# Old states transposed by 32x32 blocks on VectorE instead of on TensorE

## The edit

The old states are loaded twice. The natural copy goes into one of three buffers (hs), in which it is decayed, added to and stored in place. A second copy is loaded as blocks of 32x32 in transposed order of blocks, 32 loads per half group on ScalarE's queue, into hq; VectorE's transpose, which works on 32x32 blocks, completes the transposition in place. The products with C take two pairs at once (256 columns), in two rounds per group, placed ahead of the pairs; each pair keeps the transpose of its own result. Banks of PSUM are dealt out anew, and two small tables and rstd share memory with other tiles.

```diff
@@ -92,15 +92,16 @@
     if first:
-        head = (x(1) + [("dtend", 0)] + x(2, 3) + [("dtab", 0)] + x(4)
-                + [("bc", 0), ("decay", 0)] + x(5) + [("clamp", 0)])
-        tail = [("unit", "z", 0), ("exps", 0), ("ssd1", 0), ("unit", "z", 1), ("mask", 0), ("stack", 0)]
+        head = (x(1) + [("dtend", 0)] + x(2, 3) + [("flip", 0), ("dtab", 0)] + x(4)
+                + [("bc", 0), ("decay", 0), ("old", 0)] + x(5) + [("clamp", 0)])
+        tail = [("unit", "z", 0), ("exps", 0), ("ssd1", 0), ("unit", "z", 1), ("mask", 0), ("stack", 0),
+                ("flip", 1), ("ssd3", 0), ("pair", 0), ("old", 1)]
     else:
-        head = (x(0, 1) + [("norm", 0)] + x(2) + [("lows", 0)] + x(3) + [("bc", 0)] + x(4) + OUT8[:5] + [("decay", 0), ("clamp", 0)]
-                + OUT8[5:6] + [("exps", 0)] + OUT8[6:] + [("mask", 0)] + x(5))
-        tail = [("unit", "z", 0), ("ssd1", 0), ("unit", "z", 1)]
-    return head + tail + [("ssd3", 0), ("pair", 0), ("unit", "z", 2), ("last", 0), ("pair", 1), ("unit", "z", 3),
-                          ("pair", 2), ("pair", 3)]
+        head = (x(0, 1) + [("norm", 0)] + x(2) + [("lows", 0)] + x(3) + [("flip", 0), ("bc", 0)] + x(4) + [("old", 0)]
+                + OUT8[:5] + [("decay", 0), ("clamp", 0)]
+                + OUT8[5:6] + [("exps", 0)] + OUT8[6:] + [("mask", 0)] + x(5) + [("flip", 1)])
+        tail = [("unit", "z", 0), ("old", 1), ("ssd1", 0), ("unit", "z", 1), ("ssd3", 0), ("pair", 0)]
+    return head + tail + [("unit", "z", 2), ("last", 0), ("pair", 1), ("unit", "z", 3), ("pair", 2), ("pair", 3)]
 
...
@@ -251,18 +252,16 @@
         hfin = s1("hfin", [P, 4, P])
-        h0 = [s1(f"h0_{i}", [P, NB, P]) for i in range(2)]
-        hn = [s1(f"hn_{i}", [P, NB, P]) for i in range(2)]
-        h0t = s1("h0t", [P, NB, P])
+        hs = [s1(f"hs_{i}", [P, NB, P]) for i in range(3)]
+        hq = s1("hq", [P, NB, 2 * P])
         yoffs = s1("yoffs", [P, P + NS])
-        yo = s1("yo", [P, P])
+        yo = s1("yo", [P, 4 * P])
         c_own_mem = s1("c_own", [P, 2 * (P + LB)])
         c_own = c_own_mem[:].rearrange("p (h w) -> p h w", h=2)[:, :, 0:P].rearrange("p h (b w) -> p h b w", b=4)
         weighed = hfin[0:NS].rearrange("p q n -> p (q n)")
         hcol = s1("hcol", [P, N_KC, HPG])
         gcol = s1("gcol", [P, K_X + 1, 6])
-        gnrm = s1("gnrm", [P, 4])
-        gd = s1("gd", [P, 4])
+        gnrm, gd = c_own_mem[:, 2 * P:2 * P + 4], c_own_mem[:, 2 * P + 4:2 * P + 8]
         ssm.close()
@@ -307,8 +306,10 @@
         CHUNK_OF = (0, 0, 1, 1, 2)
-        HN_BANKS = (7, 2)
-        YOFF_BANKS = (3, 3, 1, 3)
+        HN_BANKS, LAST_BANKS = ((7, 2), (7, 2), (4, 5), (7, 2)), (4, 5)
+        YOFF_BANKS, YD_BANKS, OLD_BANKS = (3, 3, 1, 3), (6, 6, 0, 6), (3, 5)
+        HS_OF = (0, 1, 2, 0)
+        Q = P // 4
         N_CONSTS, DVE_LINKS = 8, {"ssm": 36, "sc": 8, "mix": 4, "ffn": 8, "ple": 4}
...
@@ -700,11 +706,12 @@
 
-            def load_pair(g, q):
-
-                row = (HPG * g + 2 * q) * HD
-                act.dma_start(h0[q % 2][:], ins["state_ssm"][0].rearrange("b h p n -> (h p) b n")[at(row, P)]
-                              ).then_inc(h0_loaded[q % 2], 16)
+            def load_rows(g, j):
+
+                row = (HPG * g + 2 * j) * HD
+                wait(act, hs_stored[HS_OF[j]], 16 * hs_uses(g, j))
+                act.dma_start(hs[HS_OF[j]][:], ins["state_ssm"][0].rearrange("b h p n -> (h p) b n")[at(row, P)]
+                              ).then_inc(hs_loaded[HS_OF[j]], 16)
 
@@ -721,6 +728,16 @@
                         end_hi(seg, it, 10 + AHEAD)
+
+            def load_blocks(g, r, parts):
+
+                wait(act, yo_done, 2 * g + r)
+                for part in parts:
+                    b, c = part // 4, part % 4
+                    rows = ins["state_ssm"][0, b].rearrange("h p n -> (h p) n")[at(2 * g + r, 1, 2 * P)]
+                    act.dma_start(hq[c * Q:(c + 1) * Q, b, :].rearrange("i (m n) -> i m n", n=Q),
+                                  rows.rearrange("(m i) n -> i m n", i=Q)[:, :, c * Q:(c + 1) * Q]
+                                  ).then_inc(hq_loaded[r][b // 4], 16)
 
@@ -817,24 +834,15 @@
 
-            def keep_states(g, j):
-
-                wait(act, yo_done, 4 * g + j)
-                for half in range(2):
-                    act.wait_ge(t_done, 8 * g + 2 * j + half + 1)
-                    activate(h0t[:, 4 * half:4 * half + 4, :].rearrange("p b n -> p (b n)"),
-                             ps[:, 4 + half, :], copy).then_inc(t_kept, 1)
-
             def close_pair(g, j):
 
                 act.wait_ge(yg_ready, 4 * g + j + 1)
                 activate(zs[:, j, :], chunk[:, j, :], ACT.Square).then_inc(ysq_ready, 1)
-                act.wait_ge(hd_done, 8 * g + 2 * j + 2)
-                if j < 2:
-                    load_pair(g, j + 2)
                 act.wait_ge(hn_added, 8 * g + 2 * j + 2)
                 act.dma_start(outs["ssm_sample"][0].rearrange("b h p n -> (h p) b n")[at((HPG * g + 2 * j) * HD, P)],
-                              hn[j % 2][:]).then_inc(hn_stored[j % 2], 16)
+                              hs[HS_OF[j]][:]).then_inc(hs_stored[HS_OF[j]], 16)
+                if j == 1:
+                    load_rows(g, 3)
 
@@ -880,6 +888,8 @@
                     end_out(seg, it, 2, j, pos)
+                elif kind == "out" and seg.name == "ssm":
+                    load_blocks(g, 1, range(4 * j, 4 * j + 4))
                 elif kind == "out" and seg.name == "ffnend":
@@ -927,11 +937,15 @@
                              unit_ps[:, SEQ:NT].rearrange("p (b l) -> p b l", l=LB), copy).then_inc(xpad_filled, 1)
-                    if j == 0:
-                        load_pair(g, 0)
-                        load_pair(g, 1)
+                    if j == 2:
+                        for q in range(3):
+                            load_rows(g, q)
                     if j:
                         silu_x(g, j - 1)
+                    if j < 3:
+                        load_blocks(g, 0, range(12 * j, min(12 * j + 12, 4 * NB)))
+                    if seg.start == 0 and j == 5:
+                        load_blocks(g, 1, range(0, 2 * NB))
                 elif kind == "unit" and step[1] == "z":
@@ -939,6 +953,8 @@
                     activate(zs[:, j, :], ps[:, j % 2, 0:NT], ACT.Silu).then_inc(z_ready, 1)
+                    if seg.start == 0 and j == 0:
+                        load_blocks(g, 1, range(2 * NB, 4 * NB))
                 elif kind == "bc":
@@ -964,22 +980,19 @@
                     activate(h1t[:], ps[:, 2, :], copy).then_inc(h1_kept, 1)
-                    keep_states(g, 0)
+                elif kind == "old":
+                    wait(act, yoff_done, 4 * g)
+                    act.wait_ge(yo_done, 2 * g + j + 1)
+                    activate(yo[:, at(j, 1, 2 * P)], ps[:, OLD_BANKS[j], 0:2 * P], copy).then_inc(yo_kept, 1)
                 elif kind == "last":
                     act.wait_ge(last_done, 2 * g + 1)
                     act.wait_ge(ea_loaded, 32 * (g + 1))
                     wait(act, hfin_stored, 16 * g)
                     for q in range(4):
-                        last = activate(hfin[:, q, :], ps[:, HN_BANKS[0], q * P:(q + 1) * P], copy,
+                        last = activate(hfin[:, q, :], ps[:, LAST_BANKS[0], q * P:(q + 1) * P], copy,
                                         scale=ea[:, q, P - 1:P])
                     last.then_inc(last_decayed, 1)
                 elif kind == "pair":
-
-                    wait(act, yoff_done, 4 * g + j)
-                    act.wait_ge(yo_done, 4 * g + j + 1)
-                    activate(yo[:], ps[:, YOFF_BANKS[j], P:2 * P], copy).then_inc(yo_kept, 1)
-                    if j < 3:
-                        keep_states(g, j + 1)
                     if j == 1:
@@ -1347,18 +1360,23 @@
                     of_all = hfin[:].rearrange("p q n -> p (q n)")
-                    tt(of_all, of_all, ps[:, HN_BANKS[1], :], ADD).then_inc(last_kept, 1)
+                    tt(of_all, of_all, ps[:, LAST_BANKS[1], :], ADD).then_inc(last_kept, 1)
+                elif kind == "flip":
+                    for half in range(2):
+                        dve.wait_ge(hq_loaded[j][half], 256 * (g + 1))
+                        part = hq[:, 4 * half:4 * half + 4, :].rearrange("p b n -> p (b n)")
+                        v.transpose(part, part).then_inc(hq_turned, 1)
                 elif kind == "pair":
                     y = chunk[:, j, :]
                     dve.wait_ge(yd_done, 4 * g + j + 1)
                     dve.wait_ge(ea_loaded, 32 * (g + 1))
                     dve.wait_ge(z_ready, 4 * g + j + 1)
-                    own(stt(y, xs[:, j, :], gd[:, j:j + 1], ps[:, 6, 0:NT], MUL, ADD))
+                    own(stt(y, xs[:, j, :], gd[:, j:j + 1], ps[:, YD_BANKS[j], 0:NT], MUL, ADD))
                     for half in range(2):
                         dve.wait_ge(hn_done, 8 * g + 2 * j + half + 1)
```

(103 more changed lines are left out.)

## The program it belongs to

```python
def step(h, inp):
    s, d = inp
    return d[..., None, None] * h + s, h
hT, h_prev = lax.scan(step, h0.reshape(b, G, R, P, N),
                      (jnp.moveaxis(chunk_states, 1, 0), jnp.moveaxis(chunk_decay, 1, 0)))
h_prev = jnp.moveaxis(h_prev, 0, 1)
y_off = jnp.einsum('bclgn,bcgrpn,bclgr->bclgrp', Cm, h_prev, jnp.exp(Acum))
y = (y_diag + y_off).reshape(b, nc * Q, SSM_HEADS, P)[:, :L]
```

## The kernel as it stood

| what | value |
|---|---|
| median of three runs | 2867.21 us (2866.79 to 2869.0) |
| the profiled execution's span | 2867.2 us |
| granted TensorE clock, mean | 0.998 of full speed |
| busy over the span: TensorE, VectorE, ScalarE, GpSimd | 99%, 61%, 42%, 10% |
| busy from 110 to 920 us (SSD groups), of 810 us: TensorE | 810.00 us |
| VectorE in the same stretch | 598.63 us |
| ScalarE in the same stretch | 411.00 us |
| GpSimd in the same stretch | 179.49 us |
| share of the 16 DMA engines in the same stretch, rate | 0.62, 177 GB/s |
| share of DMA from 920 to 2860 us | 0.53, 150 GB/s |

### Profiler output for the unedited kernel

The page is one execution under the profiler, slowest core; times in us unless marked ns, Lnnn a source line. Parts: engine busy times, 40 slices in busy tenths (PEclk is TensorE's granted clock), DMA queues, the critical chain, the costliest instruction groups (busy, mean ns, idle before and its releaser), DMA issues.

```text
span 2867.2 us, 52986 instructions
## 1 busy us (share of the span) xinstructions
PE 2838.8 (99%) x19824; PEld 2790.9 (97%) x19824; DVE 1742.8 (61%) x2218; ACT 1205.5 (42%) x1809; POOL 296.7 (10%) x456
## 2 busy tenths in 40 slices
PE   8999999999999999999999999999999999999998
PEld 7899999999999999999999999999999999999998
DVE  7787776877778655555455555655555555555564
ACT  5555554545545333333333335433333333333453
POOL 3221221212212100000000001000000000000100
PEclk9999999999999999999999999999999999999999
DMA  7667565565665565555555555455555555445463
GB/s 206 187 172 202 147 201 170 163 191 156 191 185 147 163 175 162 155 146 146 147 147 148 151 151 159 136 155 151 148 146 150 154 147 149 146 146 153 141 178 111
DMA packets 754112, 457.33 MB, mean 160 GB/s; under 512 B 14825, under 2 KB 747425, under 8 KB 753713
## 3 DMA queue, kind: packets, MB, share of 16 engines
q1 hardware_dynamic: 679833, 414.21, 51.0%
q10 hardware_dynamic: 73528, 39.39, 4.7%
q0 software_dynamic: 672, 2.66, 0.2%
HBM read 430.73 MB, written 25.47 MB: 159 GB/s over the span
## 4 chain that ended last, share of the span: by engine, by line
PE 96%; DVE 2%; ACT 1%; DMA 0%; POOL 0%; issue 0%; ACTq 0%; SPq 0%; DVEq 0%; POOLq 0%
PE ps L1691 30%; PE ps L1692 29%; PE ps L1693 29%; PE ps L1927 1%; PE ps L2080 1%; PE ps L1937 1%; PE ps L2097 1%; PE ps L1832 1%; PE ps L1833 1%; PE ps L1842 0%; PE ps L2093 0%; PE ps L1954 0%; PE ps L2053 0%; PE ps L2066 0%; ACT whi L693 0%
## 5 line engine op out<-in xcount | busy, mean ns | idle before, releaser
L1691 PE MATMUL ps<-n_hi,whi 128*128 128x320 f32 x4144 | 1286.9, 311 | 0.8 <-DVE chunk L1431 0.6
L1693 PE MATMUL ps<-n_hi,wlo 128*128 128x320 f32 x4144 | 1280.9, 309 | 0.0
L1692 PE MATMUL ps<-n_lo,whi 128*128 128x320 f32 x4144 | 1280.8, 309 | 0.0
L1067 DVE TENSOR_TENSOR wlo<-raw,whi 128x1024 fp32r<-128x1024 f32 x746 | 922.4, 1247 | 480.9 <-ACT whi L693 480.0
L693 ACT ACTIVATE whi<-raw 128x1024 fp32r<-128x1024 f32 x746 | 783.7, 1057 | 867.2 <-PE ps L1693 809.8
L1691 PEld LDWEIGHTS ps<-n_hi,whi 128*128 128x128 f32 x4144 | 778.1, 188 | 3.2 <-DVE chunk L1431 0.9
L1692 PEld LDWEIGHTS ps<-n_lo,whi 128*128 128x128 f32 x4144 | 778.2, 188 | 1.0
L1693 PEld LDWEIGHTS ps<-n_hi,wlo 128*128 128x128 f32 x4144 | 778.0, 188 | 0.0
L1691 PE MATMUL ps<-c_hi,whi 128*128 128x320 f32 x1728 | 535.6, 310 | 2.9 <-DVE c_lo L1376 2.4
L1692 PE MATMUL ps<-c_lo,whi 128*128 128x320 f32 x1728 | 534.8, 310 | 0.0
L1693 PE MATMUL ps<-c_hi,wlo 128*128 128x320 f32 x1728 | 534.8, 309 | 0.0
(11 more groups left out here) (301 smaller groups left out, 1803.5 us busy)
## 6 DMA issues: line engine op xcount, KB each, us to landing
raw<-in_w_in SPq DMA_DIRECT2D x322, 512.0 KB, 5.1
raw<-in_w_ffn_gate SPq DMA_DIRECT2D x88, 512.0 KB, 4.5
raw<-in_w_ffn_up SPq DMA_DIRECT2D x88, 512.0 KB, 5.0
raw<-in_w_ffn_down SPq DMA_DIRECT2D x88, 512.0 KB, 4.0
raw<-in_w_ssm_out SPq DMA_DIRECT2D x64, 512.0 KB, 4.2
h<-in_state_ssm ACTq DMA_DIRECT2D x32, 512.0 KB, 5.0
out_ssm_sample<-hn ACTq DMA_DIRECT2D x32, 512.0 KB, 5.1
raw<-in_w_sc_out SPq DMA_DIRECT2D x32, 512.0 KB, 3.9
```

Source lines behind the costliest of these rows:

```text
L1067: tt(wlo[slot][:], raw[slot][:], whi[slot][:].bitcast(F32), SUB).then_inc(lo_split, 1)
L1691: mm(out, w_h, x_h, start=first, stop=False)
L1692: mm(out, w_h, x_l, start=False, stop=False)
L1693: return mm(out, w_l, x_h, start=False, stop=last)
```

## Expected

The prediction took TensorE to bound the kernel: 2867.2 us, less 28.2 for transposes, less 2 for products, plus 3 for new waits, gives 2840 us, range 2833 to 2862.

## Timing with the edit

Change in run time: +3.2%.

The changed kernel takes 2961.56 us (median of four, 2956.78 to 2964.08), against 2868.11 us for the kernel before, measured beside it. The ratio is 1.0322, with a 95% interval of 1.031 to 1.0335: slower by some 93 us, where a gain of 27 us was forecast.

A forecast was written before the change was run, and what follows sets the result against it.

The forecast's parts named there:

- TensorE bounds the kernel: Whole kernel: TensorE busy 2838.8 of 2867.2 us, never stopping from 110 to 920 us, so work leaving it shortens the end equally.
- the transposes of the old states: TensorE, SSM groups: eight 128x128 transposes leave each of 32 pairs, 0.88 us per block, 28.2 us gained.
- products with half as many instructions: TensorE, products with C: same columns, half the instructions; 18.2 us in all before, 0 to 3 us less, say 2.
- One issue holds ScalarE for about 0.4 us: ScalarE's queue: 64 added loads per group hold it some 26 us of about 101 us.
- the lead of three pieces: Weight pieces are split three ahead, about 10 us, said to cover a burst of twelve issues (4.8 us).
- A mean load of three quarters on ScalarE: ScalarE, busy for 411 of 810 us before, was to reach about three quarters with the added issues.
- VectorE's transposes of 1.2 us each: VectorE: four added per group, about 1.2 us each, raising its busy share from 74% to about 80%.
- 3 us were allowed for new waits: Weight pieces: expected to land in time mostly, with 3 us of new waits added to the sum.
- The strongest way to the other side: SSM groups: slow 128-byte packets fill DMA, TensorE waits some 15 us per group, about 2950 us; slower had chance 0.15.
- the 29 ns of the queue's mean: DMA queue q10: average time per packet, applied to 131072 more packets, giving 240 us of all engines.
- not 0.91: DMA share: predicted to rise from 0.62 to about 0.91 with the added packets.

## Review

### Why the prediction was wrong

The main cause of the loss is the number of DMA issues on ScalarE's queue. There are 64 per group, and ScalarE, which has to split the weight pieces, stands still while it issues: the eleven issues that follow one another in one burst took 7.91 us, and the split behind them began after 8.30 us without work. With runs of 1024 bytes in both kernels (which leave out the order of the blocks), 16 issues in place of 64 took the time from 2928.96 to 2864.64 us; with the change's own loads issued by SyncE in seven of eight groups, four behind each weight piece, it fell from 2961.56 to 2879.91 us. Point by point, with the step of the prediction first in each:

- TensorE bounds the kernel, and the transposes of the old states leave its stream for a gain of 28.2 us, with 2 us from products with half as many instructions. This held. With both costs of the change cut down (few issues, short transposes) TensorE's busy time was 31.1 us under that of before, and a round of products takes 1.00 us for two pairs where two times 0.57 us stood.
- One issue holds ScalarE for about 0.4 us, 26 us per group, and the lead of three pieces, about 10 us, covers a burst of twelve (4.8 us). This is the step that failed. Loads start every 0.50 us even where none stalls (four in 1.83 us), single issues last up to 2.54 us, and twelve took from 548.04 to 556.48 us, 8.4 us. Nor was the whole lead there: the pieces split before this burst lasted TensorE 7.2 us from its start, and another 2.5 us went by behind it until the next piece was split, so TensorE stood for 3.7 us. By the same figures, as an estimate, a burst of 4.8 us would have cost next to no wait. A second burst of twelve follows one unit later, and TensorE waits again, 1.88 us. Over the kernel it waited 48.0 us for the low parts of pieces, which VectorE makes behind ScalarE's high parts, against 0.2 us before. A mean load of three quarters on ScalarE said nothing about this, as the burst stands ahead of the one split that is due.
- VectorE's transposes of 1.2 us each fit into its idle time. Their size was right (1.218 us, 32 of them), their place was not looked at: two stand on VectorE ahead of b_stack, an operand for the new states, for which the first output product waits up to 2.4 us in each of seven groups, 16.6 us in all. With the transposes cut short the change takes 2933.74 us, 27.8 us less; with few issues, 16.3 us less (2864.64 to 2848.38).
- 3 us were allowed for new waits. TensorE's idle time rose by 81.3 us, and the clock was not in the sum at all: behind one such wait TensorE was granted 0.50 of its clock for 5.7 us. Its busy time rose by 12.9 us while 31.1 us of work had left, so some 44 us went to the lower clock, an estimate from the busy time of the kernel with few issues and short transposes. Together 81.3 + 12.9 = 94.2 us, the difference of the spans.
- The strongest way to the other side was a full DMA through packets that take twice the 29 ns of the queue's mean, with about 2950 us (eight groups of 15 us on that sum make 2957 us). The time came close by luck, as the mechanism was another. From the queue's share, 8.4% of 16 engines in 2961.4 us against 4.7% in 2867.2 us, the 139264 added packets took about 13 ns each, and the share of DMA in the SSM stretch from 110 to 1020 us was 0.68, not 0.91. Short runs do cost something: 1024 bytes in place of 128, at the same number of issues, took off 32.6 us, in the trace through shorter stalls of the issues.

The Trainium skill, in the page "DMA: Bandwidth & Descriptors", section "Issuing engines are not separate DMA queues", says that DMAs initiated by the scalar, sync or gpsimd engine run on the same 16 DMA engines, and that initiating them from several saves only the sequencer's time to initiate a DMA, "which is usually small relative to the DMA itself". The trace agrees: an issue of a block load took 0.35 us in the median and its landing 3.5 us. The run with the loads on SyncE's queue fits it too, since packets and bytes stayed the same. For the kernel the sum was not small, as an issue every 0.50 us, 64 per group, was worth 81.7 us when seven groups of it left ScalarE.

### What to carry to other kernels

Count DMA issues as work of the engine that issues them, at the interval at which they start in the trace and not at the length of one, and lay each burst against the lead of whatever stands behind it on that engine; the busy column does not contain them. Where TensorE runs almost without a pause, as here, allow for more than the wait itself: most of its waits were followed by a stretch at half its clock, some 44 us in all by the estimate above. When work moves from TensorE to VectorE, look at what stands behind it in VectorE's order and who waits for that.

### What the runs showed of the hardware that was not expected

- The length of an issue hardly depended on its size: 346 ns in the median for 32 KB in 256 runs, 322 ns for 32 KB in 32 runs, 323 ns for 128 KB in 128 runs. What differs is the longest, 2542 ns against 1463 ns for the first two.
- The added packets, nearly all of 128 bytes, took about 13 ns each of a DMA engine's time (worked out from the queue's share), where the mean of the queue had been 29 ns, so short packets loaded DMA less than their number suggests.
- 448 issues more on SyncE's queue, in among the weight loads, left TensorE with 3.8 us of waits for the low parts of weight pieces in the whole run, against 48.0 us with the same loads on ScalarE's queue.
